# Full-array attention matmuls with zero-padded queries, values stored beside twos, and the denominators of a hybrid encoder layer inverted after a transfer across partitions

## The chip, the cores and the metric

The program runs on the 8 cores of one Trainium2 chip. Each core computes one sequence of the batch (2048 tokens by 1024 channels) with no exchange between cores. The metric is the device time in microseconds of the slowest core.

## What is computed

One encoder layer with three branches: dilated sliding-window attention (24 heads of 64 in three groups, dilation 1, 4 and 16), neighbourhood attention on a grid with a position bias (8 heads of 64), and cross-attention into 256 memory tokens (4 heads of 128). Cut to what matters:

```python
h = _rmsnorm(x, pre_norm)
parts = split(h @ w_in)
# A: 3 groups of 8 heads; each query sees the keys within +-64 steps of its dilated subsequence
s = einsum('nbqd,nbkd->nbqk', qb, kw) * hd ** -0.5      # masked
p = exp(s - m);  den = sum(p);  out = einsum('nbqk,nbkd->nbqd', p, vw) / den
out_a = sum over groups of softmax(lse) * out           # same as sum(num) / sum(den)
# B: 8 x 16 neighbourhood on a 32 x 64 grid, bias from rpb
p = softmax(where(col_mask, sc + bias, NEG));  out_b = p @ v
# C: softmax(q k_m) v_m, 4 heads of 128
y  = g0 * ((out_a * silu(g_a)) @ w_branch_a) + g1 * ((out_b * silu(g_b)) @ w_branch_b)
   + g2 * ((out_c * silu(g_c)) @ w_branch_c)            # g = sigmoid(gate logits + merge_bias)
x  = x + _rmsnorm(y @ w_out, post_norm)
```

## The kernel before, in words

The normalized input lies transposed in `hT` for the whole run. Weights come in slices of 512 KB through a ring of `NW` = 10 buffers. They are loaded by the Pool queue (L105) in a fixed order; the next slice is asked for when an older one is released, at the place in Pool's program where that happens.

**Prologue.** x is loaded, normalized and transposed, and the first projections start.

**Windows 0 to 11 (branch A).** Each window attends one pair of heads of one dilation group; the groups go 1, 4, 16 for the first four heads and 16, 4, 1 for the others. Between its attention steps stand "dense" chunks: projections of 8 matmuls each (L414) for the q, k and v of later windows. A q or k chunk is copied by ScalarE to one of three buffers `qbs` (L475), rotated by one matmul (L488), multiplied by VectorE (L480, L490) and added up by Pool into `qT` or `kT` (L492). An attention step is:

- scores (L735): for each key tile, one matmul per head. The 64 dimensions of head 0 lie in partitions 0 to 63 and those of head 1 in 64 to 127, so each matmul uses 64 rows of the array, and the two heads use different rows. The queries are read with a stride equal to the dilation.
- exp on ScalarE (L744), mask on VectorE (L748)
- one or two steps later, the sums (L788): per head one matmul with the values (64 columns of the array, bank `NB`) and one with a tile of twos (`DB`), so numerators of both heads stand in one bank and denominators, repeated over 64 partitions, in the other.
- at the end of a block of queries, the two banks are added to the accumulators `accn` and `accd` (L768, L771).

When a pair has seen its three groups, `fin_chunks` computes the gate (L414, L515, L517), takes the reciprocal of `accd` on VectorE in halves of 128 by 256 (L528) and multiplies on Pool (L520, L531). The halves wait in a list `dveq` from which one is taken after each mask. After window 11 stands a stretch without attention: four `fin_chunks`, the q and k of the first pair of B (`qkB_chunk`) and four `ebr_half` (a load of the bias by SP, exp on ScalarE, L640, and multiplications on Pool, L644).

**Stage B and C.** 16 groups; each has five attention items of B (L1009 scores, L1015 exp, L1022 mask by `ebr`, L1033 sums) and none, one or two of C (L1054, L1059, L1065, L1068), with dense chunks between them. The sums of an item are issued two items later. The last item of a block calls `fin`: ScalarE copies the denominators (L978), VectorE multiplies the numerators by the gate (L980) and takes two reciprocals of 128 by 256 (L985), and Pool multiplies (L988). There are 32 such blocks (16 of B, 16 of C).

**Merge stage** (L335): for eight output slices `nch` and four token blocks, three gate projections of 8 matmuls and three branch projections of 4. A barrier of all engines but TensorE stands before it and another before the output stage (L1197), which adds x and writes.

## Time and profile before

| | us |
|---|---|
| time before, median of 2 runs | 1152.32 (1150.58 to 1154.05) |
| time of the profiled execution | 1153.71 |
| its span (first to last instruction, slowest core) | 1152.2 |
| spans of the eight cores | 1141.0 to 1152.2 |
| mean granted clock of the eight cores | 0.963 to 0.973 |
| busy: TensorE, VectorE, ScalarE, Pool | 1010.4, 658.8, 508.5, 380.5 |

The profiled execution is 1.5 us longer than its span and 1.4 us longer than the median. The rows further down come from the profile of the slowest core, core 5. A row of a timeline gives start and duration in us, engine, line, operation, output and inputs, number of instructions merged, and in brackets the idle time of the engine before it with what ended it. Matmuls overlap in the pipeline: what one costs is the distance to the next start, not its duration.

### The profile page before, as it was taken

How to read it: one execution, taken by the hardware profiler on the slowest of the kernel's cores; microseconds unless marked ns; L12 is line 12 of the kernel's file. 1: busy time of each engine (PE TensorE's matmuls, PEld its weight loads, DVE VectorE, ACT ScalarE, POOL GpSimd, SP SyncE). 2: the span in 40 equal slices, each digit the busy share in tenths (PEclk: the TensorE clock that was granted, in tenths of full speed). 3: DMA queues.
4: the chain of work that ended last, by engine and by line, in shares of the span. 5: the costliest groups of instructions: out<-in, count | busy, mean ns of one | idle time of the engine just before them, and what ended most of it. 6: DMA issues, size and time to landing. Idle time of an engine off the chain costs nothing.

```text
span 1152.2 us, 19234 instructions; the slowest of 8 cores (1141.0 to 1152.2 us)
## 1 busy us (share of the span) xinstructions
PE 1010.4 (88%) x6256; PEld 496.3 (43%) x6256; DVE 658.8 (57%) x821; ACT 508.5 (44%) x763; POOL 380.5 (33%) x334
## 2 busy tenths in 40 slices
PE   2479999998889999788989987877699999999995
PEld 2344655554455554443343432322244444444442
DVE  4376457568774779565667676767732222222266
ACT  4365654433346444334556654544322222222465
POOL 0145143345553444455331112111243335333200
PEclk9799999999999999988899999989899999999998
DMA  9799021130331304822121112200430405200188
GB/s 240 161 136 111 7 38 19 19 38 1 38 38 19 38 1 47 99 44 51 31 36 20 19 20 38 36 1 1 55 55 1 55 1 73 38 1 1 55 273 275
DMA packets 66080, 64.27 MB, mean 56 GB/s; under 512 B 2688, under 2 KB 59008, under 8 KB 65920
## 3 DMA queue, kind: packets, MB, share of 16 engines
q0 software_dynamic: 55200, 30.41, 22.4%
q1 hardware_dynamic: 10784, 32.64, 9.0%
q8 instruction: 53, 0.87, 0.3%
q14 instruction: 43, 0.35, 0.1%
HBM read 85.06 MB, written 8.39 MB: 81 GB/s over the span
## 4 chain that ended last, share of the span: by engine, by line
PE 70%; DVE 9%; DMA 8%; issue 6%; ACT 4%; POOL 2%; SPq 0%; DVEq 0%; ACTq 0%; POOLq 0%
PE psall L414 33%; PE psall L335 22%; PE psall L735 3%; DMA xs<-x 3%; PE psall L788 3%; PE psall L1033 3%; DVE t L985 2%; DMA rp<-rpbg 2%; DMA accn<-x 2%; PE psall L488 1%; PE psall L1009 1%; DVE pA L1022 1%; DMA ring<-w_in 1%; POOL multi L644 1%; DVE tF L528 1%
## 5 line engine op out<-in xcount | busy, mean ns | idle before, releaser
L414 PE MATMUL psall<-hT,ring 128*128 128x512 bf16 x1536 | 379.6, 392 | 17.0 <-DMA ring<-w_in 12.1
L414 PEld LDWEIGHTS psall<-hT,ring 128*128 128x128 bf16 x1536 | 143.6, 100 | 201.6 <-issue 62.7
L335 PE MATMUL psall<-hT,ring 128*128 128x512 bf16 x768 | 183.1, 382 | 3.9 <-DVE tF L980 2.7
L1157 DVE TENSOR_TENSOR tt<-psall,sg 128x512 f32<-128x512 f32 x96 | 66.2, 691 | 180.6 <-ACT sg L1146 173.2
L1146 ACT ACTIVATE sg<-psall,mb_sb 128x512 f32<-128x512 f32 x96 | 65.9, 688 | 176.0 <-PE psall L335 176.0
L414 PE MATMUL psall<-ring,hT 128*128 128x256 bf16 x1024 | 133.7, 280 | 7.5 <-ACT vA L436 4.8
L414 PEld LDWEIGHTS psall<-ring,hT 128*128 128x128 bf16 x1024 | 107.0, 116 | 36.2 <-issue 18.2
L480 DVE TENSOR_TENSOR t<-psall,multi 128x512 f32<-128x512 f32 x96 | 66.1, 688 | 98.6 <-ACT multi L475 73.6
L335 PEld LDWEIGHTS psall<-hT,ring 128*128 128x128 bf16 x768 | 75.4, 98 | 96.1 <-issue 7.0
L492 POOL TENSOR_TENSOR qT<-t,t 128x512 bf16<-128x512 f32 x48 | 65.1, 1356 | 155.5 <-DVE t L490 129.3
L985 DVE RECIPROCAL t<-t 128x256 f32<-128x256 f32 x64 | 109.7, 1734 | 1.3 <-ACT t L978 0.2
L744 ACT ACTIVATE pA<-psall 128x896 bf16<-128x896 f32 (+1 forms) x80 | 77.9, 974 | 61.2 <-PE psall L735 47.2
L475 ACT ACTIVATE multi<-psall 128x512 bf16<-128x512 f32 x96 | 57.4, 598 | 93.5 <-PE psall L414 91.2
L1015 ACT ACTIVATE pA<-psall 128x1024 bf16<-128x1024 f32 (+3 forms) x80 | 73.3, 916 | 40.1 <-PE psall L1009 37.8
L492 POOL TENSOR_TENSOR kT<-t,t 128x512 bf16<-128x512 f32 x48 | 66.8, 1397 | 63.0 <-DVE t L490 63.0
L1022 DVE TENSOR_TENSOR pA<-pA,multi 128x1024 bf16<-128x1024 bf16 (+4 forms) x112 | 67.5, 612 | 35.1 <-ACT pA L1015 31.6
L748 DVE TENSOR_TENSOR pA<-pA,multi 128x896 bf16<-128x896 bf16 (+1 forms) x80 | 61.9, 774 | 43.5 <-ACT pA L744 43.5
L1160 POOL TENSOR_TENSOR uu<-tt,tt 128x512 f32<-128x512 f32 x32 | 40.6, 1267 | 114.2 <-DVE tt L1157 114.2
L490 DVE TENSOR_TENSOR t<-psall,multi 128x512 f32<-128x512 f32 x96 | 65.0, 682 | 0.2 <-DVE t L490 0.2
L105 POOL DMA_DIRECT2D ring<-w_in x44 | 40.2, 918 | 62.9 <-DMA accn<-x 29.2
L735 PE MATMUL psall<-qT,kT 64*128 64x256 bf16 (+2 forms) x384 | 49.1, 355 | 11.9 <-ACT pA L744 8.4
L528 DVE RECIPROCAL tF<-accd 128x256 f32<-128x256 f32 x32 | 55.9, 1747 | 5.3 <-POOL za L531 4.4
(103 smaller groups left out, 1198.8 us busy)
## 6 DMA issues: line engine op xcount, KB each, us to landing
ring<-w_in POOLq DMA_DIRECT2D x44, 512.0 KB, 7.7
xs<-x SPq DMA_DIRECT2D x16, 512.0 KB, 5.3
out<-on SPq DMA_DIRECT2D x16, 512.0 KB, 3.8
accn<-x SPq DMA_DIRECT2D x8, 512.0 KB, 12.1
accd<-x SPq DMA_DIRECT2D x8, 512.0 KB, 12.3
rp<-rpbg SPq DMA_DIRECT2D x16, 224.0 KB, 2.6
ring<-w_mem POOLq DMA_DIRECT2D x4, 512.0 KB, 7.6
ring<-w_out POOLq DMA_DIRECT2D x4, 512.0 KB, 17.1
```

The costliest lines, as they stand in the source:

```text
L335: m = pe.matmul(banks[bank_i][0:ncols, 0:n_], lhsT=wv[:, c, col0:col0 + ncols], rhs=r, start=(c == 0), stop=(c == nchunk - 1))
L414: m = pe.matmul(banks[bank][:, cols], lhsT=lhs_fn(c), rhs=rhs_fn(c), start=(c == 0), stop=(c == 7))
L480: sch.op("dve", lambda e: e.tensor_tensor(out=t1s[i1][:, :], in0=banks[bx][:, :], in1=ropeC[:, sl], op=ALU.mult), reads=[bkey(bx), ("ropeC ...
L492: sch.op("pool", lambda e: e.tensor_tensor(out=dst[:, sl], in0=t1[:, :], in1=t2[:, :], op=ALU.add), reads=[("t1", i1), ("t2", i2)], writes ...
L528: sch.op("dve", lambda e: e.reciprocal(out=tF[:, o:o + 256], in_=accd[:, jj, s2]), reads=[("accd", jj)], writes=["tF"])
L735: m = pe.matmul(banks[SB + h][:, scol:scol + nq], lhsT=kT[h * 64:(h + 1) * 64, k0:k0 + dil * 127 + 1:dil], rhs=qT[h * 64:(h + 1) * 64, qq: ...
L744: sch.op("act", lambda e: e.activation(out=p[:, :, lo:hi], in_=sv, func=AF.Exp, scale=0.125), reads=[bkey(SB), bkey(SB + 1)], writes=[("p" ...
L985: sch.op("dve", lambda e: e.reciprocal(out=tD[:, o:o + 256], in_=tD[:, o:o + 256]), reads=[kD], writes=[kD])
L1015: sch.op("act", lambda e: e.activation(out=p[:, :, 0:ncol], in_=sv, func=AF.Exp, scale=0.125), reads=[bkey(SB), bkey(SB + 1)], writes=[("p ...
L1022: sch.op("dve", lambda e: e.tensor_tensor(out=pv_, in0=pv_, in1=ev, op=ALU.mult), reads=[("p", ip), ("ebr", 2 * pair), ("ebr", 2 * pair + ...
L1146: sch.op("act", lambda e: e.activation(out=sgs[b][:, :], in_=banks[b][:, :], func=AF.Sigmoid, bias=mb_sb[:, b * 8 + nch:b * 8 + nch + 1]), ...
L1157: sch.op("dve", lambda e: e.tensor_tensor(out=tts[b][:, :], in0=banks[3 + b][:, :], in1=sgs[b][:, :], op=ALU.mult), reads=[bkey(3 + b), (" ...
```

## The change

It alters how the attention of A and B uses the array, how denominators are inverted, and what stands where:

- **Scores.** `qT` gets a second plane: head 0's queries in partitions 0 to 63 of plane 0, head 1's in partitions 64 to 127 of plane 1, the rest zero. Each score matmul uses all 128 rows with the same keys. The rotated q is written by Pool into its `qbs` buffer and put into the planes by two SP transfers; q of stage B is written by two ScalarE copies of 64 partitions.
- **Sums.** The value tiles hold, per pair, 64 columns of head 0, 64 twos, 64 columns of head 1. One 128-column matmul per head and segment gives values and denominators. Bank 0 then has head 0's numerators in partitions 0 to 63 and its denominators in 64 to 127, bank 1 the reverse.
- **Inversion.** One row of denominators per head goes by SP to a tile of 128 by 8 (C: 128 by 4; A: 128 by 32), is inverted by one VectorE instruction, goes to DRAM and comes back repeated over partitions. The steps are put off by a count of ticks, `later(n, f)`, with one `tick()` per item of B and C and two per step of A.
- **Order.** The q and k chunks of the first pair of B move into window 11, the last four `fin_chunks` into groups 1 and 2 of stage B, and the barrier before the merge stage is replaced by dependences per tile.
- **Space.** `NW` goes from 10 to 8, the scratch of the software queue is set to 8192, C's query buffers go from four to two.

The diff, cut to its core:

```diff
-NW = 10
+NW = 8
...
+    nc = bass.Bass("TRN2", target_bir_lowering=False, dynamic_dma_scratch_size=8192)
...
-    vA_cms = [sb("vA", [128, 16, 256], BF16) for _ in range(2)]
+    vA_cms = [sb("vA", [128, 16, 384], BF16) for _ in range(2)]
...
+        qTs = [es_.enter_context(sb("qT", [128, 2, S], BF16)) for _ in range(2)]
+        for i, q_ in enumerate(qTs):
+            for h in range(2):
+                sch.op("dve", lambda e: e.memset(q_[64 - 64 * h:128 - 64 * h, h, :], 0.0), writes=[("qz", i, h)])
+        sch.op("dve", lambda e: e.memset(vvs[0][:, :, 1, :], 2.0), writes=[("v2", 0)])
...
+                sch.op("pool", lambda e: e.tensor_tensor(out=qbs[iq], in0=t1[:, :], in1=t2[:, :], op=ALU.add),
+                       reads=[("t1", i1), ("t2", i2)], writes=[("qb", iq)])
+                for h in range(2):
+                    r_ = slice(64 * h, 64 * h + 64)
+                    sch.dma("sp", out=dst[r_, h, sl], in_=qbs[iq][r_, :], reads=[("qb", iq)],
+                            writes=[(dn, slot, h, tb)], semkey="qz%d%d%d" % (slot, h, tb))
...
+                for h in range(2):
+                    r_ = slice(64 * h, 64 * h + 64)
+                    sch.op("dve", lambda e: e.tensor_tensor(out=accn[r_, jj, sl], in0=accn[r_, jj, sl],
+                                                            in1=accd[r_, jj, sl], op=ALU.mult),
...
                             m = pe.matmul(banks[SB + h][:, scol:scol + nq],
-                                          lhsT=kT[h * 64:(h + 1) * 64, k0:k0 + dil * 127 + 1:dil],
-                                          rhs=qT[h * 64:(h + 1) * 64, qq:qq + dil * (nq - 1) + 1:dil],
+                                          lhsT=kT[:, k0:k0 + dil * 127 + 1:dil],
+                                          rhs=qT[:, h, qq:qq + dil * (nq - 1) + 1:dil],
...
+                            for h in range(2):
+                                v0 = 192 * jj + 64 * h
+                                m = pe.matmul(banks[(NB, DB)[h]][:, bc:bc + n], lhsT=vA[:, kt, v0:v0 + 128],
+                                              rhs=p[:, h, scol + off:scol + off + n],
...
-                for n in range(5):
+                for tb in range(4):
+                    dense += [qkB_chunk(0, 0, tb), qkB_chunk(0, 1, tb)]
+                for n in range(8):
                     dense.insert(4 * n + 3, ebr_half)
...
+        def fin(z, zkey, two):
...
+            if two:
+                def dcopy(b_, r0):
+                    sch.op("act", lambda e: e.activation(out=R[r0:r0 + 1, :], in_=banks[b_][r0:r0 + 1, :], func=AF.Copy),
...
+                dcopy(NB, 64)
+                nmul(DB, 64)
+                dcopy(DB, 0)
+                nmul(NB, 0)
...
+            def mid():
+                sch.op("dve", lambda e: e.reciprocal(out=rg, in_=rg), reads=rk, writes=rk)
+                sch.dma("sp", out=scr[i, 0:nd_].rearrange("(p f) -> p f", p=128), in_=rg, reads=rk,
+                        writes=[("scr", i)], semkey="sC%d" % i)
...
+            later(2, mid)
+            later(3, back)
+            later(5, last)
...
-        dve_flush()
-        sch.barrier(pe=False)
+        settle()
```

`back` brings the inverted row from DRAM with SP, repeated over 64 partitions per head (128 for C), and `last` is the Pool multiplication. Branch A has the same three steps in `fin_start`, with ticks 1 and 2, put into the first half of the window; its chunks stand in the second half.

## Rows read from the trace of the kernel before

**Rows 1.** Windows by stage: length, then busy time per engine, granted clock, DMA share, GB/s
```profile
93.60:457.10 363.50, 341.95 (x2582) 188.89 (x2582) 242.85 (x324) 172.50 (x244) 156.79 (x121) 1.00 0.26 30
457.10:530.30 73.20, 61.59 (x438) 36.25 (x436) 44.27 (x47) 26.66 (x43) 40.87 (x44) 0.91 0.51 66
530.30:831.50 301.20, 249.47 (x1473) 100.72 (x1472) 207.77 (x239) 156.10 (x217) 70.35 (x70) 0.94 0.18 28
831.50:843.10 11.60, 10.40 (x37) 4.09 (x38) 6.73 (x5) 2.12 (x3) 3.96 (x4) 0.78 0.06 8
```

**Rows 2.** Waits of TensorE in 530.3 to 831.5: total us, times, longest
```profile
PE psall L1033 <- DVE pA L1022: 26.7, 17, 3.0
```

**Rows 3.** Groups by line of VectorE: busy us, mean ns, idle before
```profile
L985 DVE RECIPROCAL t<-t 128x256 f32<-128x256 f32 x64 | 109.7, 1734 | 1.3 <-ACT t L978 0.2
```

**Rows 4.** Timeline around 561 us, stage B
```profile
560.86 0.64 PE L1033 MATMUL psall<-pA,vA 128*64 128x448 bf16 x4 [2.65 <-DVE pA L1022]
...
562.40 3.59 PE L414 MATMUL psall<-hT,ring 128*128 128x512 bf16 x8
```

**Rows 5.** Timeline of TensorE, one attention step at dilation 4
```profile
191.54 1.04 PE L414 MATMUL psall<-ring,hT 128*128 128x256 bf16 x8
192.51 0.38 PE L788 MATMUL psall<-pA,vA 128*64 128x192 bf16 x4
...
193.01 0.57 PE L735 MATMUL psall<-qT,kT 64*128 64x192 bf16 x4
193.51 0.82 PE L414 MATMUL psall<-hT,ring 128*128 128x512 bf16 x3
```

**Rows 6.** The same at dilation 16
```profile
302.41 0.41 PE L788 MATMUL psall<-pA,vA 128*64 128x128 bf16 x8
...
302.98 1.15 PE L735 MATMUL psall<-qT,kT 64*128 64x128 bf16 x8
304.06 0.60 PE L414 MATMUL psall<-hT,ring 128*128 128x512 bf16 x2
```

**Rows 7.** The same in stage B
```profile
643.51 0.41 PE L1033 MATMUL psall<-pA,vA 128*64 128x512 bf16 x2
643.75 0.38 PE L1033 MATMUL psall<-pA,twos 128*64 128x512 bf16 x2
644.07 0.39 PE L1009 MATMUL psall<-qT,kT 64*128 64x384 bf16 x4
644.39 1.90 PE L414 MATMUL psall<-hT,ring 128*128 128x512 bf16 x8
```

**Rows 8.** Groups by line of TensorE in 530.3 to 831.5
```profile
L414 PE MATMUL psall<-hT,ring 128*128 128x512 bf16 x577 | 146.5, 400 | 0.0
```

**Rows 9.** Timelines of window 11 and the stretch after it
```profile
486.01 0.58 ACT L640 ACTIVATE rp<-rp 128x448 f32<-128x448 f32 x1 [10.66 <-DMA rp<-rpbg]
...
487.64 0.61 PE L735 MATMUL psall<-qT,kT 64*128 64x256 bf16 x4 [7.81 <-ACT pA L744]
...
506.77 23.61 PE L414 MATMUL psall<-hT,ring 128*128 128x512 bf16 x96
```

**Rows 10.** Transfers: the page's issues, and landings of three weight loads issued at 900.0
```profile
rp<-rpbg SPq DMA_DIRECT2D x16, 224.0 KB, 2.6
...
DMA to landing us min/median/max: 7.5/9.5/11.2
```

**Rows 11.** Timelines of the merge stage around 900 us
```profile
897.48 1.89 PE L335 MATMUL psall<-hT,ring 128*128 128x512 bf16 x8
...
902.66 1.67 PE L335 MATMUL psall<-hT,ring 128*128 128x512 bf16 x7
...
900.00 2.70 POOL L105 DMA_DIRECT2D ring<-w_in  x3
```

**Rows 12.** Timelines of Pool and ScalarE in window 3, the rotated q
```profile
193.90 1.26 POOL L492 TENSOR_TENSOR qT<-t,t 128x512 bf16<-128x512 f32 x1 [7.44 <-DVE t L490]
...
198.62 0.60 ACT L475 ACTIVATE multi<-psall 128x512 bf16<-128x512 f32 x1
```

More of the change, by code:

```diff
@@ L417, in mm_group, with later, tick, settle @@
             sch.op("pe", f, reads=rkeys, writes=[bkey(bank)])
-        dveq = []
-        def dve_flush(keep=0):
-            while len(dveq) > keep:
-                dveq.pop(0)()
+        evq = []
+        def later(n, fn):
+            evq.append([n, fn])
+        def tick():
+            for x_ in evq:
+                x_[0] -= 1
+            due = [x_ for x_ in evq if x_[0] <= 0]
+            for x_ in due:
+                evq.remove(x_)
+            for x_ in due:
+                x_[1]()
+        def settle():
+            while evq:
+                tick()
         def v_half(wname, slot, kp, u, tok0, stp, last):
@@ L436, in f @@
                     sch.op("act", lambda e: e.activation(
-                        out=vAs[slot][:, 2 * kp:2 * kp + 2, :],
-                        in_=banks[b][:, :].rearrange("p (u n) -> p u n", u=2), func=AF.Copy),
+                        out=vvs[slot][:, 4 * kp:4 * kp + 4, 0:3:2, :],
+                        in_=banks[b][:, :].rearrange("p (u h d) -> p u h d", u=4, d=64), func=AF.Copy),
                         reads=[bkey(b)], writes=[("vA", slot, kp)])
@@ L1098, in build @@
                     dense.insert(3 * k_ + 2, ebr_half)
+            if gi in (1, 2):
+                for tb in (2 * gi - 2, 2 * gi - 1):
+                    ch = fin_chunks(1, 1, tb, True)
+                    dense.append(lambda c_=ch: (c_[0](), c_[1]()))
+            if gi == 3:
+                zinherit(1)
             done = 0
@@ L1121, in build, with was @@
     yT = sb("yT", [128, 8, S], BF16).__enter__()
+    def was(*names):
+        return [k for k in sch.state if isinstance(k, tuple) and k[0] in names]
+    for nch in range(8):
+        for tb in range(4):
+            sch.inherit(("yT", nch, tb), *was("vA", "v2", "qT", "qz"))
+    for b in range(3):
+        sch.inherit(("wbr", b), *was("qT", "qz", "kT"))
+        sch.inherit(("sg", b), *was("kT", "ebr", "qT", "qz"))
+        sch.inherit(("tt", b), *was("kT", "ebr"))
+    sch.inherit("uu", *was("kT", "ebr"))
     zs = (za, zb, zc)
```

237 lines of the change are left out of this document (140 added, 97 removed).

## The prediction

> **What bounds the kernel now.** I read four views. First the table of windows by stage [rows 1]. In it one compares TensorE's busy time with the length: 342 of 363 us in windows 1 to 10, so that stretch is TensorE's own work; but 250 of 301 us in stage B and C and 62 of 73 us in window 11 and the stretch after it, with the granted clock down to 0.94 and 0.91. Second, who TensorE waited for in stage B: the sums wait for VectorE's mask, 26.7 us in 17 waits [rows 2]. Third, what VectorE does there: 64 reciprocals of 1.73 us, 110 us of its 208 busy us [rows 1, 3]. Fourth, the timeline at such a place: the sums start after 2.65 us of idling behind a mask that stood behind reciprocals, and the eight 512-column matmuls after it take 3.59 us where eight take 1.9 elsewhere [rows 4, 7]: the clock was at its lower level (1.2 of 2.4 GHz) for a while. So a wait costs more than its length.
>
> Prices of TensorE at the upper level: 24 matmuls of 512 columns start between 897.48 and 902.66 [rows 11], 0.216 us each, 0.42 ns per column.
>
> **Attention step by step.** Two matmuls of 64 columns of the array (or 64 rows) for the two heads run together: two of 512 columns take 0.24 us (643.51 to 643.75) [rows 7], one pass and not two. The change gives this up for the scores (each head streams by itself) and keeps it for the sums (two full matmuls for two pairs). What it gains is the switch between forms: eight 256-column matmuls from 191.54 should end at 192.40, the sums start at 192.51 [rows 5], 0.10 us lost; likewise between sums and scores and after the scores.
> - Dilation 1 and stage B. A B step takes 0.88 us from 643.51 to 644.39 and 0.10 before it, 0.98 [rows 7]. After: scores and sums 2 x 512 columns each, 4 x 0.216 = 0.86. A dilation 1 step comes out even by the same prices.
> - Dilation 4: 192.51 to 193.51 and 0.10, 1.10 us [rows 5]. Sums after: 896 columns, 0.38. Scores: the strided q is slower. Two head pairs (192 and 256 columns) take 0.50 with the switch at their end, some 0.37 without, twice the price per column; one after the other 0.74. Together 1.12: no gain, over 32 steps.
> - Dilation 16: 302.41 to 304.06 and 0.10, 1.75 us. Its four pairs of scores take 1.08, 0.27 per pair for 128 columns (about 0.24 without the switch) [rows 6]. After: 8 x 0.24 = 1.92 and sums 8 x 128 columns, 0.43, together 2.35. 16 steps x 0.6 = +10 us.
>
> No row shows a full-height matmul with strided q. Bounds: from the price per contiguous column (32 x 0.37 + 16 x 1.5 = 36 us less than reckoned) to the double of a pair (+55). I take the pair's time, because a pair already brings all 128 partitions into the array. With 1 or 2 us for block borders with many short segments, A's attention is +8 us.
>
> At this place the Trainium skill speaks against the change: TensorEngine Tiling (Array Packing), Theoretical Speedup, gives a factor of up to 2 to a split array where a dimension is 64 or less, and the padded scores do without it. The trace agrees for one pair of matmuls (0.24 us for two of 512 columns) [rows 7]; it is rival 3 below.
>
> **Stage B and C.** TensorE's own work after, all from 0.216: dense 577 matmuls [rows 8], 124.6; the 128 of 256 columns for B's second values (8 chunks x 2 x 8), 13.8; C's 96 matmuls, 20.7; scores: 148 tiles of 64 columns per pair, 4 pairs, 2 heads, 75,776 columns, 32.0; sums the same, 32.0; and four `fin_chunks` that move in, 32 matmuls, 6.9. Sum 230 us. The reciprocals become 32 short ones, so the wait for masks goes. Next in line is the loop scores, exp, scores with one pair of banks, and the two copies and two multiplications per B block in place of one each. I take 20 us of idling (where dense chunks stand between the steps there was none before, as the starts of [rows 7] show; bounds 8 and 45, the latter from the 52 that the stage has now [rows 1]). 301.2 - 250 = **-51**.
>
> The new wait is VectorE's reciprocal for the gathered row, which stands one item after the sums; masks are queued behind it and the sums of two items later wait for those. SP transfers of this size class land in 2.6 us [rows 10], 1.5 us of copies come first, so 4.1 to 4.5 us after the sums, and one item is 2.2 to 2.7 us with the mask's own chain of some 1.5 us: hidden, as the sums come two items later. The way through DRAM (two more landings) is awaited by SP and Pool, which nobody needs at once. SP queues the bias loads behind it, a few us in the first four groups, in the 20.
>
> **Window 11 and after.** The 96 matmuls alone at 506.77 take 23.6 us [rows 9], 20.7 at full price: 64 of them (q and k) move into window 11, 32 into B. What the window then holds by the code: 96 matmuls of 512 columns (four `fin_chunks`, eight of q and k) and 192 of 256 (memory's k and v, B's values), 41.5; eight steps of 0.86, 6.9; together 48.4. The stall that ScalarE has for a bias load (10.66 us, TensorE 7.81) [rows 9] comes while weights are loading, and stays: I keep 12 us. 73.2 - 60 = **-13**, bounds -20 and -3.
>
> **Start of the merge stage.** 36 matmuls (7.8 us) take 11.6 at clock 0.78 [rows 1]. Without the barrier 3.7 us go and 1.5 come for bank 0, held by the last block: **-2**.
>
> **The ring of 8.** When the first two slices of the merge stage are done, six buffers hold weights in use and two the next gates, where three are needed; the third is loaded only when a buffer is free. Pool reaches that at 900.00, 2.5 us after the border at 897.48 [rows 11]; the first of the loads landed after 7.5 us [rows 10], at 907.5. It is needed at 902.66: 4.9 us of waiting, and some 2.5 us for the clock afterwards [rows 4]. The same at the middle of the stage: **+15**, bounds 0 and 20. Before, ten buffers held all three.
>
> **The rest.** Five memsets ahead of the rope tables' memsets hold SP's loads of x in the prologue: +2, with bounds 0 and 5; no row prices them. Windows 1 to 10 have 21.6 us in which TensorE isn't busy [rows 1]: fewer reciprocals against new waits for transfers, -4 (-8 to +10). The 48 q chunks get two SP transfers each. The `fin_start` transfers have half a window, 15 us or more, and are hidden.
>
> **Sum.** +8 - 4 - 51 - 13 - 2 + 15 + 2 = -45 against the profiled execution's 1153.7, which is 1.4 over the median: **1108 us**.
>
> **The rivals.**
> 1. The gather is on VectorE's path. For: bias loads landed after 10 us when weights were loading (the 10.66 us wait) [rows 9]. Against: the median is 2.6 and B has weight loads in flight less than half of the time. It decides from landings of about 5 us: at 7.5 us each of 32 blocks holds the masks 3 us, 96 us, and the sum gives about 1205. This is the slower side.
> 2. The q transfers hold the ring of three `qbs`. In window 3 Pool ends the first add at 195.16; transfer 2.6 and two issues make about 198.2; the same buffer is written at 198.62 [rows 10, 12]: a margin of 0.4 us. With a weight load in flight ScalarE waits some 3 us per window, exps queued behind it: 12 x 3 = +36, **1144**.
> 3. The switch of form isn't what the 0.10 to 0.15 us are, and they stay: scores double (B 16, dilation 1 7, dilation 4 12, dilation 16 15, together 50 us) with nothing back against a reckoned -2: **1160**. Against: between matmuls of one form the distance is 0.216 without a remainder [rows 11], and 0.10 more stands only where the form changes [rows 5]. By the page's factor alone this is the result.
> 4. Better than reckoned: strided q at the price of contiguous, or no stall in the merge stage: **1075**.
>
> **How the numbers follow.** Forecast 0.60, rivals 0.10, 0.12, 0.05, 0.13. Range 1082 to 1148: from the low bounds of stage B and the ring (-27) to rival 2; outside are rival 1, rival 3 and a part of 4, 0.2. About 2% is what can be told from no change: below 1129 faster, 0.60 + 0.13 = 0.73; 1129 to 1175, rivals 2 and 3, 0.17; above, 0.10.
>
> **What would show it.** In the profile after: VectorE's busy time down by over 100 us (64 reciprocals, 110, and A's 32 of the same size, 55, against some 35 of added pieces); the wait of the sums for the mask gone; score starts at dilation 16 about 0.24 us apart, one by one; dense matmuls 0.216 us after the last score; a wait of L335 for a weight transfer of about 5 us twice; stage B in about 250 us. Wrong it is if VectorE's short reciprocals show idle time before them (rival 1), or ScalarE's copies to `qbs` wait for a transfer (rival 2), or the score matmuls run in 0.05 us per 128 columns (rival 4).

## The result and the profile after

| | before | after |
|---|---|---|
| median (range), us | 1154.45 (1150.58 to 1155.90, 10 runs) | 1246.16 (1226.64 to 1317.07, 11 runs) |
| ratio of undisturbed runs | | 1.0679 [1.0641, 1.0717] |
| profiled execution, span | 1153.71, 1152.2 | 1239.16, 1237.1 |
| spans of the eight cores | 1141.0 to 1152.2 | 1204.3 to 1237.1 |
| mean granted clock | 0.963 to 0.973 | 0.935 to 0.946 |
| busy: TensorE, VectorE, ScalarE, Pool | 1010.4, 658.8, 508.5, 380.5 | 1021.9, 543.8, 524.3, 360.1 |

The change made the kernel slower, by some 79 us (0.0679 x 1154). The forecast was 1108. Ratios compare undisturbed runs, in which the cores of neither half of the chip show a lowered clock; where a kernel had too few of them for a ratio (`a_noinv_qcopy`, `a_nn_all`), the times of its undisturbed runs stand. A ratio is turned into microseconds by 1154, so that kernels measured at different times can be compared.

Work fell, waiting rose: VectorE lost the 115 us it was meant to lose (658.8 to 543.8), TensorE's busy time grew by 11.5, the span by 85. The first look goes to the stages. These lengths in us between the same landmarks (the first score matmul of each window, the first gate matmul of each quarter of the merge stage) come from the records of one core of each kernel, given in brackets:

```
                            before(5)  after(0)  a_noinv(3)  a_nn_all(0)  b_norecip(1)  b_quarters(0)
windows 0 to 4                156.6     176.1      177.4       157.3        158.2          158.3
windows 5 and 6                85.4     113.1       96.8        93.4         81.1           85.3
windows 7 to 10               121.4     134.0      131.4       120.7        121.4          121.4
window 11, stretch after       73.2      65.1       63.8        64.1         64.5           67.4
stage B and C                 301.2     299.4      274.0       265.4        263.2          291.3
merge, first quarter           66.0      78.7       62.2        63.4         62.1           67.0
merge, second and third       124.3     138.2      138.7       138.0        124.4          124.3
```

Windows 5 and 6 grew by 28 us, the other windows by 32, stage B and C shrank by 2 where 51 were forecast, and the first quarter of the merge stage grew by 13.

One row depends on the core. Stage B and C takes 294.9 to 301.2 us on the eight cores of before and 272.3 to 274.2 on those of `a_noinv`, but 286.2 to 303.9 on those of after and 284.8 to 313.0 in `a_qcopy`. The metric is the slowest core, so it takes the longest of eight such lengths.

The same in the view of windows that [rows 1] has of before: length, busy time per engine with instructions, granted clock, share of the DMA engines, GB/s.

```profile
98.20:521.40 423.20, 364.28 (x2168) 225.59 (x2206) 228.38 (x327) 170.83 (x244) 144.62 (x113) 0.94 0.26 43
521.40:586.50 65.10, 51.33 (x360) 35.30 (x362) 21.38 (x34) 27.11 (x44) 30.84 (x35) 0.92 0.62 94
586.50:885.90 299.40, 243.03 (x1262) 119.62 (x1283) 128.78 (x240) 173.15 (x248) 69.21 (x69) 0.95 0.36 53
885.90:964.60 78.70, 65.59 (x282) 28.89 (x288) 15.80 (x24) 17.34 (x25) 25.61 (x22) 0.88 0.32 44
```

The row that the prediction calls windows 1 to 10 holds windows 0 to 10. In it, 59 us are now not TensorE's (423.2 less 364.28), and the clock is 0.94 where it was 1.00 [rows 1]. In stage B and C VectorE has 128.78 us of work instead of 207.77, and it bought nothing.

Who waits for whom comes next: total, times, longest, of the whole span.

```profile
POOL accd L1086 <- DMA memT<-scr: 60.0, 5, 17.7
POOL za L554 <- DVE accn L551: 53.8, 15, 10.5
...
ACT multi L496 <- DMA qT<-multi: 49.7, 17, 7.1
...
POOL accd L1086 <- DMA tF<-scr: 29.0, 4, 11.3
```

The same view of SP's queue:

```profile
SPq L50 <- DMA scr<-rgC: 98.7, 26, 10.5
```

L1086 is `last`, Pool's multiplication by the returned row; L496 is ScalarE's copy of a q chunk into its `qbs` buffer (L475 before). SP, whose queue is served in order, stood 98.7 us before the landing of a write to DRAM. The landings of the 96 q transfers, and then of all that touch `scr` in stage B and C, have a median near what was reckoned and a tail that was not:

```profile
L105 SPq DMA_DIRECT2D qT<-multi x96: 461/487/1776, 55.0 to 513.2; - x96
...
DMA to landing us min/median/max: 1.8/2.0/9.9
```

```profile
L105 SPq DMA_DIRECT2D scr<-rgC x30: 320/370/1784, 607.8 to 886.3; - x30
...
DMA to landing us min/median/max: 1.4/3.9/10.9
```

**One return transfer, followed to TensorE.** The start of the merge stage shows the chain at its longest. Rows of a timeline of all engines, as in [rows 4].

```profile
883.65 1.26 POOL L1086 TENSOR_TENSOR accn<-t,tF 128x512 bf16<-128x512 f32 x1 [2.90 <-DMA tF<-scr]
884.86 1.83 POOL L105 DMA_DIRECT2D ring<-w_in  x2
885.01 0.59 ACT L1054 ACTIVATE tF<-psall 1x512 f32<-1x512 f32 x1 [3.57 <-POOL accn L1086]
885.66 0.48 SPq L105 DMA_DIRECT2D rgC<-tF  x1
885.85 3.57 PE L336 MATMUL psall<-hT,ring 128*128 128x512 bf16 x8 [2.18 <-DVE rgC L1071]
886.34 0.44 SPq L105 DMA_DIRECT2D scr<-rgC  x1
...
895.10 0.18 DVE L1071 RECIPROCAL rgC<-rgC 128x4 f32<-128x4 f32 x1 [9.24 <-DMA rgC<-tF]
...
897.40 2.65 SPq L105 DMA_DIRECT2D memT<-scr  x2
...
904.38 1.27 POOL L1086 TENSOR_TENSOR accd<-t,memT 128x512 bf16<-128x512 f32 x1 [17.70 <-DMA memT<-scr]
...
910.49 1.26 POOL L1086 TENSOR_TENSOR accn<-t,t 128x512 bf16<-128x512 f32 x1 [4.84 <-DMA t<-scr]
912.78 1.26 POOL L1086 TENSOR_TENSOR accn<-t,tF 128x512 bf16<-128x512 f32 x1 [1.03 <-DMA tF<-scr]
...
916.29 1.29 POOL L1273 TENSOR_TENSOR uu<-tt,tt 128x512 f32<-128x512 f32 x1
...
917.69 1.29 DVE L1270 TENSOR_TENSOR tt<-psall,sg 128x512 f32<-128x512 f32 x2 [20.54 <-POOL uu L1273]
...
918.53 1.01 PE L336 MATMUL psall<-za,ring 128*128 128x512 bf16 x2 [12.85 <-DVE tt L1270]
```

Pool issues two weight loads at 884.86. The gather of the last block (the transfer that lays its row of denominators over 128 partitions, 2 KB), issued at 885.66, is awaited until 895.10, 9.4 us later (median 1.9 for its kind). The DRAM write issued at 886.34, of the block two before it, holds SP until 897.40, 11.1 us. The return issued then is awaited until 904.38. Only after that can Pool do the two items queued behind, at 910.49 and 912.78, and the merge stage's own additions (L1273) from 916.29; VectorE stood 20.54 us for a buffer that Pool had to read, TensorE 12.85 us for the bank. Nobody "needs" the returned row; everybody needs Pool.

**Inside stage B** the same chain is shorter and comes more often:

```profile
617.21 0.33 SPq L105 DMA_DIRECT2D tF<-scr  x1
...
623.91 1.25 POOL L1086 TENSOR_TENSOR accn<-t,tF 128x512 bf16<-128x512 f32 x1 [3.89 <-DMA tF<-scr]
625.13 1.25 POOL L554 TENSOR_TENSOR za<-accn,t 128x512 bf16<-128x512 f32 x1
626.48 0.60 ACT L544 ACTIVATE t<-psall 128x512 f32<-128x512 f32 x1 [7.19 <-POOL za L554]
...
627.18 0.69 DVE L546 SCALAR_TENSOR_TENSOR t<-t,psall 128x512 f32<-128x512 f32 x1 [5.79 <-ACT t L544]
...
630.87 1.01 PE L1164 MATMUL psall<-pA,vm 128*128 128x512 bf16 x2 [6.56 <-DVE t L1044]
```

The return issued at 617.21 is awaited until 623.91, 6.7 us later; Pool's gate multiplication (L554) is behind it, ScalarE's gate copy (L544) needs a buffer that L554 frees, VectorE needs ScalarE, and TensorE waits 6.56 us for a bank that VectorE reads. **In branch A** it is VectorE that waits directly, for the row in L551, with everything queued behind:

```profile
305.08 1.41 DVE L551 TENSOR_TENSOR accn<-accn,accd 64x512 f32<-64x512 f32 x2 [5.16 <-DMA accn<-scr]
...
307.35 1.86 PE L423 MATMUL psall<-hT,ring 128*128 128x512 bf16 x4 [7.09 <-DVE t L501]
```

The transfer of that row was issued at 298.48, 6.6 us before. The 7.09 us stand in window 5.

### The profile page after: what moved, and what is told of

It is laid out like the page before. It is cut to its first block, busy times and chain, and to the rows that moved or that the text cites. A ratio compares the mean times of both kernels' runs of the same rounds, so it can differ in the third digit from the quotient of the medians.

```text
span 1237.1 us, 18921 instructions; the slowest of 8 cores (1204.3 to 1237.1 us)
## 1 busy us (share of the span) xinstructions
PE 1021.9 (83%) x5517; PEld 552.9 (45%) x5616; DVE 543.8 (44%) x815; ACT 524.3 (42%) x795; POOL 360.1 (29%) x318
## 4 chain that ended last, share of the span: by engine, by line
PE 53%; DMA 22%; DVE 7%; issue 6%; POOL 4%; ACT 4%; SPq 2%; DVEq 0%; POOLq 0%; ACTq 0%
PE psall L423 23%; PE psall L336 18%; DMA scr<-rgC 6%; PE psall L788 5%; DMA qT<-multi 3%; DMA ring<-w_in 2%; PE psall L841 2%; SPq L105 2%; DMA rp<-rpbg 2%; DMA tF<-scr 2%; DMA out<-on 1%; PE psall L1109 1%; DMA accn<-x 1%; DMA xs<-x 1%; PE psall L1132 1%
## 5 line engine op out<-in xcount | busy, mean ns | idle before, releaser
L423 PE MATMUL psall<-hT,ring 128*128 128x512 bf16 x1479 | 377.0, 396 | 36.9 <-DVE t L501 16.6
L423 PEld LDWEIGHTS psall<-hT,ring 128*128 128x128 bf16 x1536 | 154.8, 102 | 205.0 <-issue 60.5
L517 POOL TENSOR_TENSOR multi<-t,t 128x512 bf16<-128x512 f32 x48 | 65.1, 1356 | 215.6 <-DVE t L511 113.7
L336 PEld LDWEIGHTS psall<-hT,ring 128*128 128x128 bf16 x768 | 76.3, 100 | 107.4 <-issue 20.9
L423 PEld LDWEIGHTS psall<-ring,hT 128*128 128x128 bf16 x1024 | 109.5, 116 | 28.7 <-issue 9.3
L496 ACT ACTIVATE multi<-psall 128x512 bf16<-128x512 f32 x96 | 57.4, 597 | 131.8 <-PE psall L423 64.5
L788 PE MATMUL psall<-qT,kT 128*128 128x256 bf16 (+2 forms) x384 | 84.2, 359 | 25.8 <-ACT pA L798 10.2
L1122 DVE TENSOR_TENSOR pA<-pA,multi 128x1024 bf16<-128x1024 bf16 (+4 forms) x112 | 62.6, 561 | 69.1 <-ACT pA L1115 65.4
L802 DVE TENSOR_TENSOR pA<-pA,multi 128x896 bf16<-128x896 bf16 (+1 forms) x80 | 59.5, 745 | 41.1 <-ACT pA L798 40.9
L1273 POOL TENSOR_TENSOR uu<-tt,tt 128x512 f32<-128x512 f32 x32 | 40.6, 1267 | 108.4 <-DVE tt L1270 108.3
L788 PEld LDWEIGHTS psall<-qT,kT 128*128 128x128 bf16 x384 | 43.4, 122 | 42.5 <-issue 27.2
L105 POOL DMA_DIRECT2D ring<-w_in x44 | 40.2, 918 | 57.3 <-DMA accn<-x 30.1
L1275 POOL TENSOR_TENSOR yT<-uu,tt 128x512 bf16<-128x512 f32 x32 | 40.5, 1265 | 52.9 <-DVE tt L1270 52.5
```

The lines of the kernel that those rows point to most:

```text
L105: self.eng[e].dma_start(out=out, in_=in_).then_inc(d[0], 16)
L336: m = pe.matmul(banks[bank_i][0:ncols, 0:n_], lhsT=wv[:, c, col0:col0 + ncols], rhs=r, start=(c == 0), stop=(c == nchunk - 1))
L423: m = pe.matmul(banks[bank][:, cols], lhsT=lhs_fn(c), rhs=rhs_fn(c), start=(c == 0), stop=(c == 7))
L517: sch.op("pool", lambda e: e.tensor_tensor(out=qbs[iq], in0=t1[:, :], in1=t2[:, :], op=ALU.add), reads=[("t1", i1), ("t2", i2)], writes=[( ...
L788: m = pe.matmul(banks[SB + h][:, scol:scol + nq], lhsT=kT[:, k0:k0 + dil * 127 + 1:dil], rhs=qT[:, h, qq:qq + dil * (nq - 1) + 1:dil], sta ...
```

## The experiments

Sixteen kernels ran. The edits are to the kernel named in each heading; a kernel's name begins with b where it starts from the kernel before and with a where it starts from the one after.

### The ring (before)

```diff
-NW = 10
+NW = 8
```

> The kernel before with a ring of 8 weight buffers instead of 10, nothing else. If the smaller ring costs what the prediction said (two late gate weights in the merge stage, 4.9 us of waiting and some 2.5 us of lower clock each), 15 us more than before. If the ring is a main cause of the slowdown, 30 us or more. If the loads are in time after all, no change.

Ratio to before 1.0122 [1.0083, 1.0161], +14 us against the +15 of the prediction. TensorE waits twice in the merge stage, where it did not before:

```profile
PE psall L335 <- DMA ring<-w_in: 11.0, 2, 5.7
```

### Taking the inversion out (after)

`a_noinv`: the steps `mid` and `back` and the gather are gone in A and in B and C; `last` stays and multiplies data at hand.

```diff
-                sch.dma("sp", out=rg[...], in_=R[...], ...)        # gather
...
-            later(2, mid)
-            later(3, back)
             later(5, last)
```

> The changed kernel without the inversion: no gather, no reciprocal, no way through DRAM, in branch A and in stage B and C; the last multiplications stand where they stood and use data at hand. It leaves out the division by the denominators. Theory 1: the round trips hold Pool and VectorE and through them ScalarE and TensorE, in windows 5 and 6, in groups 0 to 3 and 12 to 15 and at the start of the merge stage; without them 50 to 80 us less than the changed kernel. Rival 2 (the array form itself costs it): within 15 us of the changed kernel.

1.0220 [1.0186, 1.0255] against 1.0679: 53 us come back. They come back where the chains above stand: by the table of stages 25 in stage B and C, 16 in windows 5 and 6 and 16 in the first quarter of the merge stage (these are single cores, so they add up to 57 and not to 53). With the inversion gone the eight cores agree on stage B and C within 2 us.

Which part of the chain costs? Two halves of it, in B and C alone:

```diff
 a_noreturn                            a_onlyreturn
             later(2, mid)            -            later(2, mid)
-            later(3, back)                        later(3, back)
             later(5, last)                        later(5, last)
```

> The changed kernel, in stage B and C without the transfer that brings the inverted row back (it leaves out the division there; the gather, the reciprocal and the way to DRAM stay, A is unchanged). If the return and Pool's wait for it are the cost: groups 0 to 15 take 275 us as without any inversion, and the first quarter of the merge stage 62 us, some 40 us less in all than the changed kernel. If VectorE's wait for the gather is (rival 1 of the prediction): within 10 us of the changed kernel.

> The changed kernel, in stage B and C without gather, reciprocal and the write to DRAM; the return transfer stays at its tick, of rows written once at the start (it leaves out the division there). If the length of the chain of three transfers is the cost, the return alone arrives in time: groups 0 to 15 near 275 us. If the return itself (256 KB in 64 copies per head, up to 5 us) is too long for its place: near the changed kernel's 300.

1.0416 [1.0380, 1.0452] and 1.0413 [1.0383, 1.0444]: 30 and 31 us back, whichever half is left, with A's inversion still there. Stage B and C is 281.5 (core 1) and 277.1 us (core 0) long in them, the first quarter of the merge stage 62.2 and 63.4, so each half taken away alone recovers 34 to 38 of the 42 us that B and C's inversion costs in these two stages. In the time of the kernel that is less than the 40 expected. The halves have no price each; the whole chain of three landings has one, and it falls when the chain is shortened at either end. Two rivals fall here. VectorE's wait for the gather (rival 1) is still there in `a_noreturn`, and its median core has 278.3 us in stage B and C where `a_noinv` has 273.8, so there that wait costs some 5 us at most. The traffic of the return, 256 KB per block, isn't the cost either: `a_onlyreturn` keeps it whole. Pool's waiting by itself is no measure of it. With only the return left Pool waits as long in its longest group

```profile
POOL accd L1073 <- DMA memT<-scr: 44.1, 6, 10.5
```

against 42.3 us for this group in stage B and C of after. The traffic of the same kernel shows in the view of windows, stage B and C on core 3: 58 GB/s, where after has 53.

```profile
564.50:841.50 277.00, 242.81 (x1315) 121.58 (x1314) 132.68 (x211) 173.71 (x253) 76.93 (x76) 0.98 0.32 58
```

Both kernels have one thing more in common: SP's 98.7 us of waiting for the DRAM write are gone.

If the chain is only late, later steps should cure it. `a_last` is after with other counts (with them the row of one late block of C is overwritten before its use):

```diff
-            later(3, back)
-            later(5, last)
+            later(4, back)
+            later(7, last)
```

> The changed kernel with the return transfer of a block one tick later and Pool's multiplication two ticks later (4 and 7 in place of 3 and 5). If Pool waiting for the return, with its other work queued behind, is what the round trips cost in stage B and C: 10 to 25 us less than the changed kernel. Rival (the waits only move, since three sets of buffers go round and the next block's copies must wait for the old multiplication): no change or slower.

1.0761 [1.0722, 1.0800]: not the 10 to 25 us less that were expected, but 9 us more than after. The profiled executions don't show the 9 us (stage B and C and the first quarter of the merge stage together 377 us on core 0, where after has 378), so what is shown is that it doesn't get faster. SP now waits 33.1 us for the write instead of 98.7, and the time stays, so that wait alone doesn't set it; Pool waits longer for its largest group, 68.2 us where it was 60.0.

A step that is put off holds its buffers and Pool's place as much later as it starts later. The records give the time from the end of VectorE's multiplication of a block's numerators to Pool's multiplication (median of the 32 blocks), beside the sum of the two stages on the same core:

| | after (0) | a_last (0) | a_onlyreturn (0) | a_noreturn (1) | a_noinv (3) |
|---|---|---|---|---|---|
| from the block to Pool, us | 15.5 | 19.3 | 5.5 | 0.2 | 0.2 |
| stage B and C and first merge quarter, us | 378 | 377 | 341 | 344 | 336 |

Short delays go with short stages, and among the cores of after too: stage B and C takes 286 us on core 6, where the delay is 13.6, and 304 on core 3, where it is 16.6. A delay longer than that of after doesn't cost more in `a_last`. That the delay is the cause wasn't isolated: a longer stage also makes the items, and so the delay, longer.

### The q transfers (after)

`a_qcopy` puts q into the planes by two VectorE copies of 64 partitions instead of the two transfers:

```diff
-                    sch.dma("sp", out=dst[r_, h, sl], in_=qbs[iq][r_, :], ...)
+                    sch.op("dve", lambda e: e.tensor_copy(out=dst[r_, h, sl], in_=qbs[iq][r_, :]), ...)
```

> The changed kernel with the rotated q put into its two planes by two VectorE copies of 64 partitions, issued one job later, instead of two SP transfers. Theory 1 (small transfers hold in-order queues; here ScalarE waits 49.7 us in all for the transfer that frees its q buffer): 20 to 40 us less than the changed kernel's 1232 in fast runs, and these waits gone. Rival (these waits lie beside TensorE's own longer work): less than 5 us.

1.0603 [1.0560, 1.0647], 9 us back in the slowest core, between the theory's 20 and the rival's 5. The stages say more. Windows 0 to 10 are 25 us shorter in the median over the cores (421.7 to 396.5), and the median span of the eight cores falls by 24 us, from 1226.2 to 1202.1. The slowest core gets only 9 of them because its stage B and C, which the edit doesn't touch, came out at 313.0 us, above all cores of after. `a_noinv_qcopy` has both edits:

> Both edits: q by VectorE copies and no inversion (it leaves out the division by the denominators), so no small transfer is left but the bias loads. Theory 1: it reaches the time that the sum of the prediction gave, 1108, within 20 us. Rival 2 (full-height scores and the order of the chunks cost more than reckoned): it stays above 1150.

Its fastest run is 1160.2 us, far above the 1108 of the first theory and above the 1150 of the rival, and 20 less than `a_noinv` (1.0220 x 1154 = 1180). This 1160.2 is one run and isn't scaled; fastest run against fastest run, each over the fastest of the kernel before in the same set of runs, the difference to `a_noinv` is 17. In windows 0 to 10 the transfers cost 22 us without the inversion (407.1 to 385.5, medians) and 25 with it: in branch A neither hides the other. Where they cost is seen in window 0 of after. ScalarE's row is the one the prediction named as the sign of rival 2:

```profile
98.00 10.96 SPq L105 DMA_DIRECT2D qT<-multi  x4
...
104.20 0.60 ACT L496 ACTIVATE multi<-psall 128x512 bf16<-128x512 f32 x1 [7.08 <-DMA qT<-multi]
...
104.94 0.38 PE L509 MATMUL psall<-multi,perm 128*128 128x512 bf16 x1 [4.46 <-ACT multi L496]
```

Window 0 is 28.1 us before, 36.2 after (36.2 to 40.2 on the eight cores) and 29.4 in every kernel with copied q.

### The shape of the attention, the evictions, the place of the chunks

Three repairs on top of `a_noinv_qcopy`, which leaves out the division. `a_nn_rows` gives each score matmul its 64 rows again:

```diff
-   lhsT=kT[:, k0:k0 + dil * 127 + 1:dil], rhs=qT[:, h, qq:...]
+   lhsT=kT[h * 64:(h + 1) * 64, k0:k0 + dil * 127 + 1:dil], rhs=qT[h * 64:(h + 1) * 64, h, qq:...]
```

> The changed kernel with q by VectorE copies and no inversion (leaves out the division), and the score matmuls on 64 rows again, the heads side by side, read from the same planes. If the prediction's prices hold (gain 0.12 per step in stage B, none at dilation 1 and 4, loss 0.6 at dilation 16): about the same in all, windows 4 to 7 each 1.5 to 2.5 us shorter, stage B longer by about 10. Rival (full-height scores cost more than their columns): 15 us or more less than the same kernel with full-height scores.

0.9968 [0.9951, 0.9986], 1151 us, 9 below 1160.2, and 14 by fastest against fastest; all of it in A and window 11. Stage B doesn't get the 10 us longer that were expected. The timeline of TensorE for one step of dilation 16:

```profile
340.19 0.61 PE L841 MATMUL psall<-pA,vA 128*128 128x128 bf16 x8
340.63 2.06 PE L788 MATMUL psall<-qT,kT 128*128 128x128 bf16 x8
342.75 1.67 PE L423 MATMUL psall<-hT,ring 128*128 128x512 bf16 x7
```

(This is after.) Sums 0.44 for eight, scores 2.12 to the next start, 2.56 per step against the 1.75 of [rows 6]. The starts of the eight scores are 0.24 us apart in the median, which is the price that the prediction took; what it lacks is the distance from the last score to the next matmul, 0.47 us in the median of the 16 steps (mean 0.39, and 0.37 in `a_noinv_qcopy`). The mean step is 2.50 us where 2.35 was said. Stage B doesn't gain by the form: 272.3 to 275.6 us with the full height (`a_noinv`, and cores 0 to 5 of `a_noinv_qcopy`), 273.9 to 277.1 with 64 rows.

`a_nn_evict` has one copy and one multiplication per block of B:

```diff
-            if two:
+            if False:
                 def dcopy(b_, r0):
```

> The changed kernel with q by VectorE copies and no inversion (leaves out the division), and at the end of a block of B one ScalarE copy and one VectorE multiplication of 128 partitions on the two banks instead of two and two of 64 (it takes the numerators of one bank for both heads). If these alternating reads of the two banks hold the next sums: 10 to 20 us less than the same kernel with two and two. Rival (the loop of scores and exp): no change.

0.9987 [0.9968, 1.0006], 1153 us, 7 below 1160.2 (11 by fastest against fastest), at the lower end of the 10 to 20 expected, and stage B and C goes from 273.9 to 265.9, on all cores alike (264.1 to 265.9).

`a_nnr_place` is `a_nn_rows` with the last chunks of a pair spread over the whole window:

```diff
-                mid_ = lo_ + (nd - lo_) // 2
+                mid_ = lo_
```

> The kernel with q copies, no inversion (leaves out the division) and scores on 64 rows, with the final chunks of A spread over the whole window again and not put into its second half. If their crowding is what makes windows 5 and 6 and window 11 longer than in the kernel before (44.6 and 49.0 against 40.2 and 40.9 without reciprocals): 8 to 12 us less than with them in the second half. Rival (the two multiplications of 64 partitions per chunk on VectorE are the cost wherever they stand): under 4 us.

0.9928 [0.9906, 0.9951], 5 us less than `a_nn_rows`, where 8 to 12 were expected. The two intervals touch, so this term is barely clear of the noise.

Are these terms separate, or one idle time counted several times? `a_nn_all` has all three, `a_mended` is after with nothing left out, copied q and the 64-row scores:

> The kernel after without any inversion (the division is left out), with q copied by VectorE, and with all three further repairs at once: scores on 64 rows per head, one copy and one multiplication per block of B, the gate chunks spread over the whole window. If the costs are separate terms they add: the fastest run without inversion and with copied q took 1160.2 us, less 13 for the scores, 11 for the evictions, 5 for the placing is about 1132, a ratio of 0.98 to the kernel before. If they are one and the same idle time counted three times (the rival), it stays at the best of the single ones, 1146 or above, 0.993. Stage B and C: 266 us by either.

> The kernel after with nothing left out, with the two repairs that do not touch the inversion: q copied by VectorE instead of the transfers, and scores on 64 rows per head. If the inversion by transfers is a term by itself, it costs here what it cost beside the other repairs, some 53 us: about 1224 (with copied q) less up to 13 for the scores, 1211 to 1222, a ratio of 1.05 to 1.06, still slower than the kernel before. Rival: the inversion costs only because TensorE's other delays push the chain together, and then the two repairs recover more than their own 9 and 13 and it comes to 1195 or less, 1.035.

`a_nn_all`: 1131.74 and 1132.97 us, where 1132 had been worked out from the times as measured. Fastest against fastest on one scale, 1165 less 14, 11 and 4 is 1136, and it comes to 1137. They add, and the rival's 1146 is not met; with 9, 7 and 5 in place of these the sum would be 1139, so a single term is known to some 5 us only. `a_mended`: 1.0488 [1.0452, 1.0525], 1211 us, at the lower end of what the first theory gave (1211 to 1222) and far from the rival's 1195. Against `a_nn_rows` (1151), which differs from it by the inversion alone, the inversion costs 60 us. It isn't the company of the other delays that makes it dear.

What stage B is worth without any inversion: 

```profile
531.70:797.10 265.40, 233.17 (x1261) 104.98 (x1284) 120.33 (x192) 163.31 (x232) 65.87 (x72) 0.98 0.20 30
```

(The view of windows of `a_nn_all`, stage B and C.) TensorE's own work is 233 us, where the prediction had 230; the idle rest is 32, where it had 20. With full-height scores and two copies and multiplications per block, `a_noinv` has 236.67 of 274.00.

### The reciprocals (before)

`b_norecip` leaves the 96 reciprocals of 128 by 256 out, and with them the division, and changes nothing else:

> The kernel before without any of its 96 reciprocals of the denominators (it leaves them out and multiplies by the denominators), all else in place. It prices what an inversion that costs VectorE nothing could gain. By the prediction's reading of the waits for the mask: 40 to 55 us less than before, 1100 to 1112. Rival (the loop of scores, exp and one pair of banks is nearly as late): less than 20 us.

0.9591 [0.9564, 0.9618], -47 us, within the 40 to 55 expected: that is the whole prize of the change's main idea. In stage B the wait of [rows 2] is nearly gone:

```profile
PE psall L1029 <- DVE pA L1018: 0.8, 2, 0.6
```

Three attempts at some of it without a transfer. `b_poolpow` has Pool compute the reciprocals as a power of -1:

```diff
-   sch.op("dve", lambda e: e.reciprocal(out=tF[:, o:o + 256], in_=accd[:, jj, s2]), ...)
+   sch.op("pool", lambda e: e.tensor_tensor(out=tF[:, o:o + 256], in0=accd[:, jj, s2],
+                                            in1=m1[:, 0:1].broadcast_to((128, 256)), op=ALU.pow), ...)
```

> The kernel before with the reciprocals done by Pool as a power of -1, on the same halves of 128 by 256 in the same places. If one takes Pool under 2.5 us it gains most of what leaving them out gains; if it takes over 5 us, Pool's queue becomes the bound, with 12 us per block and three blocks in 17 us, and the kernel is slower than before.

4.2157 times the time before; the lines of Pool give the reason (busy, mean ns):

```profile
L987 POOL TENSOR_TENSOR t<-t,m 128x256 f32<-128x256 f32 x64 | 2632.2, 41128 | 4.3
```

`b_quarters` cuts each reciprocal to 128 by 128 and takes only one of them ahead of a mask, the rest behind it:

```diff
-                for _ in range(2 if len(dveq) > 2 else 1):
-                    if dveq:
-                        dveq.pop(0)()
+                nrec = 4 if len(dveq) > 4 else 2
+                if dveq:
+                    dveq.pop(0)()
                 if mask is not None:
                     mask()
+                for _ in range(nrec - 1):
+                    if dveq:
+                        dveq.pop(0)()
```

> The kernel before with the reciprocals of B and C in pieces of 128 by 128 instead of 128 by 256, one piece ahead of each mask and one or three behind it. The work of VectorE is the same or a little more. If what costs is the mask standing behind long reciprocals: 8 to 20 us less than before. Rival (in the last four groups VectorE's sum of work is the bound, 18.8 us of 25): under 5 us.

0.9936 [0.9915, 0.9958], 7 us faster than before, just under the 8 to 20 expected, and faster than both kernels of this case. Cutting and reordering weren't tried apart. The sums still wait for masks, for less (26.7 before, [rows 2]):

```profile
PE psall L1033 <- DVE pA L1022: 16.1, 13, 2.8
```

`b_cquart` adds to it, for C, denominators laid in quarters over four groups of 32 partitions, one reciprocal of 128 by 128 straight from the bank, and four short matmuls that spread the result:

```diff
+   m = pe.matmul(banks[DB][32 * j_:32 * j_ + 32, 0:128], lhsT=twos[:, 0:32], rhs=p[:, mt, 128 * j_:...], ...)
+   e.reciprocal(out=rq[:, :], in_=banks[DB][:, 0:128])
+   m = pe.matmul(banks[b_][:, 128 * j_:128 * j_ + 128], lhsT=sel[:, j_, :], rhs=rq[:, :], ...)
```

> The kernel before with reciprocals of 128 by 128 for B, and for C's 16 blocks denominators of a quarter of the queries in each 32 partitions, so that one reciprocal of 128 by 128 does for 512 queries; four short matmuls spread the result over the partitions again and VectorE multiplies. VectorE has about 0.9 + 0.7 us in place of 3.5 per C block, 30 us less in all; TensorE has 0.2 us more. If VectorE's sum of work is the bound of the last four groups: these fall from 25 us to about 19 and the kernel is 25 to 40 us faster than before. If the mask behind long reciprocals was all: as b_quarters, 7 us faster.

0.9967 [0.9948, 0.9986]: not the 25 to 40 us faster that were hoped for, and not even as fast as `b_quarters` by the middle of the interval (3.6 us; the two intervals overlap). TensorE's in-order queue now waits for the reciprocal itself (core 5):

```profile
PE psall L1020 <- DVE rq L1012: 14.5, 4, 3.8
...
PE psall L1100 <- DVE rq L1012: 9.4, 4, 2.8
```

## Why the prediction was wrong

The forecast was -45 us and the result is +79. (By its own terms the sum is 1107.3; 1108 was written.) In the order of its steps:

- **Stage B and C, -51: the step that failed.** "The way through DRAM (two more landings) is awaited by SP and Pool, which nobody needs at once." Pool is needed at once: the gate chunks (L554), the ring's loads and the merge stage's additions stand behind its wait. SP is too, since the next block's gather stands behind its wait for the DRAM write. The prediction followed one landing, priced it at 2.6 us from the median of a single kind, a load of 224 KB and not a transfer of its size [rows 10], and let the other two go free. Measured, a landing of this path has a median of 3.9 us and reaches 10.9 (transfers that touch `scr`). `a_noinv` prices the inversion at 53 us over the whole kernel, `a_mended` against `a_nn_rows` at 60; either half of the chain removed in B and C gives 30 or 31. The rival that was written for it (rival 1) had the place wrong: it put the price on VectorE's masks, and `a_noreturn`, which keeps the gather, has 275.2 to 284.5 us in stage B and C. The reciprocal at L1071 waited 33.9 us in 14 places, 9.2 of them once, where 96 were priced, and TensorE's wait for masks in stage B is 7.0 us in two places.
- **What stays of stage B.** Own work 230 predicted, 233 measured with 64-row scores and 237 at full height. Idling 20 predicted, 32 measured with one copy and one multiplication, 37 with two of each (`a_noinv`). The bounds were 8 and 45. The prize itself was sound in kind: `b_norecip` shows 47 us for the reciprocals over the whole kernel.
- **Window 11, -13:** measured -8 (73.2 to 65.1), -9 without the inversion.
- **Start of the merge stage, -2:** +13. Without the barrier the tail of stage B reaches into it, by the 17.70 us of Pool's wait. With no inversion it is 62.2 to 63.4, -3 or -4, close to the -2 reckoned: it is the late chain that shows here.
- **Ring of 8, +15:** +14 by `b_ring8`, and in after TensorE waits 9.3 us in two places for the ring (4.9 each had been reckoned). Right, with its working.
- **Branch A's attention, +8:** 9 to 14 by `a_nn_rows` against `a_noinv_qcopy`, 13 by `a_mended` against `a_qcopy`. The price of a strided score, 0.24 us, was right; the end of the step was left out, so that dilation 16 costs 2.50 us a step in the mean where 2.35 was said. The bounds were -36 and +55, and the pair's time was the row to take.
- **Windows 1 to 10, -4:** +60 on the core of the table, failed in two parts. Windows 5 and 6 grew by 28 us; 16 of them are the inversion (`a_noinv`), where L551 waits for the inverted row in VectorE's queue. The prediction had called these transfers hidden, since they "have half a window". And rival 2 came true: ScalarE waited 49.7 us in 17 places for q transfers (landings up to 9.9 us), and they cost branch A 22 to 25 us. It had been given 3 us a window for 12 windows, 36. The scores at full height are the bullet above.
- **Forms, rival 3:** not the case: the sums leave no remainder at their switch (340.19 to 340.63), and the scores at full height cost 9 to 14 us in all and not its 50. But the gain from fewer switches isn't seen in the length of stage B either. **Rival 4** neither: strided q costs what the pair cost, and the ring's stalls are there.

The account from below: 1132 for `a_nn_all`, 14 for the doubled evictions (1146 less 1132; 7 to 11 when the other repairs are absent), 5 for the placing, 9 for the full-height scores, 20 for q's transfers (1180 less 1160.2), 53 for the inversion: 1233. The steps are differences taken one on top of the other, so the sum has to meet the end and proves nothing; that each is worth about its own when taken alone is what `a_nn_all` and `a_mended` add. What parts `a_nn_all` from the forecast, 24 us, is in stage B (265.4 for 250) and in windows 5 and 6 (93.4 for 85.4).

By the Trainium skill, DMA: Bandwidth & Descriptors, Latency and other measured facts, a transfer has a fixed cost of about 2 us, most of it the confirmation that the data has landed. This case's trace agrees for the median of the q transfers, 2.0 us, and not for their longest, 9.9, nor for the DRAM writes of 2 KB, 5.0 at the median; the measurements decide.

What stays open: why single small transfers take 9 to 11 us. The two at 885.66 and 886.34 followed weight loads issued 0.8 and 1.5 us earlier, and this is no accident of two rows. On the eight cores of after, 552 q transfers were issued with no weight load of Pool's queue in flight: the longest took 3.7 us. Of the 216 issued with one in flight, 29% took over 5 us, up to 9.9. Of the gathers it is 7% of 297 and 61% of 87. No run took the weight loads away, so that these are the cause isn't shown. Nor was the inversion tried on another queue than SP's, or with two more buffers for blocks under way.

## What to carry to other kernels

A value that left an engine through SP and DRAM and came back cost waits on every queue that it touched, because the queue that awaited the last landing had work behind it that TensorE asked for. So follow each wait one queue further than the value's own reader, and price it by the slowest landing of its kind, not by the median. When an engine's long instructions stand ahead of a short one that TensorE awaits, cut and reorder them first: 7 us came from cutting and reordering, a change of some ten lines, and the route around them cost 53 to 60 us where 47 were to be won. Where several small costs are suspected, take all of them out in one kernel: if that kernel comes out at the sum, they are separate. And where the slowest core decides, look at all cores by stage: a gain of 24 us in the median core showed as 9.

## What was not expected of the hardware

- Pool's power of -1 on 128 by 256 takes 41.1 us, 24 times VectorE's reciprocal of the same tile (1.73).
- On 128 partitions, VectorE's reciprocal grows with the elements per partition: 128 by 256 in 1.73 us, 128 by 32 in 0.35, 128 by 4 in 0.17:

```profile
L1071 DVE RECIPROCAL rgC<-rgC 128x4 f32<-128x4 f32 x16 | 2.7, 169 | 14.8 <-DMA rgC<-tF 9.2 <-DMA rgC<-memT 3.4 <-DMA rgC<-t 2.1
...
L572 DVE RECIPROCAL rgB<-rgB 128x32 f32<-128x32 f32 x4 | 1.4, 352 | 12.7 <-DMA rgB<-accd 12.7
```

- The smaller write was the slower one, by the page's issues (KB each, median us to landing): 

```profile
scr<-rgC SPq DMA_DIRECT2D x16, 4.0 KB, 1.5
scr<-rgC SPq DMA_DIRECT2D x16, 2.0 KB, 5.0
```

The pieces per partition are 32 and 16 bytes. The small ones are also more often issued beside other transfers; among those issued beside another SP transfer with no weight load in flight (all cores) the medians are still 1.6 and 4.1 us.

- The chain of three landings spreads the cores: stage B and C takes 286.2 to 303.9 us on the eight cores of after, 294.9 to 301.2 on those of before, and 272.3 to 274.2 on those of `a_noinv`, in one execution each.
